# Router products per channel block behind the output projection, and experts on unnormed rows

**Profile.** One profiled execution on the slowest core, in us unless ns is written; L12 is line 12 of the kernel. 1 busy time (PEld: TensorE's weight loads), 2 busy tenths in 40 slices (PEclk: granted clock), 3 DMA queues, 4 the chain that ended last, 5 costly groups with the idle time before them and its releaser, 6 DMA issues. The chain is left out here.

```text
span 1420.0 us, 23706 instructions
## 1 busy us (share of the span) xinstructions
PE 1289.3 (91%) x10242; PEld 1003.8 (71%) x10242; DVE 491.3 (35%) x879; ACT 449.1 (32%) x773; POOL 132.4 (9%) x194
## 2 busy tenths in 40 slices
PE   3999999999999999889998874999999999999967
PEld 3999987788999987889998863644454444454425
DVE  6332243433356655813446739101010010100104
ACT  5432215333243565624554724110101101011002
POOL 2310000000222110101110120000000010000000
PEclk9999999999999999989999786999999999999996
DMA  5222228441352233231213664499999999999945
GB/s 207 90 90 90 74 106 327 179 178 60 128 178 88 81 97 138 70 104 53 61 52 110 251 217 184 181 391 429 431 431 430 432 431 430 429 430 431 429 174 142
DMA packets 65416, 313.66 MB, mean 221 GB/s; under 512 B 29730, under 2 KB 38306, under 8 KB 43059
## 3 DMA queue, kind: packets, MB, share of 16 engines
q1 hardware_dynamic: 63035, 308.27, 55.4%
q0 software_dynamic: 2304, 4.26, 0.8%
HBM read 295.80 MB, written 20.84 MB: 223 GB/s over the span
## 5 line engine op out<-in xcount | busy, mean ns | idle before, releaser
L838 PE MATMUL pp<-ht_h,w_h 128*128 128x260 f32 x1280 | 270.1, 292 | 9.7 <-DVE ht_l L1977 9.7
L838 PE MATMUL pp<-ht_h,w_l 128*128 128x260 f32 x1280 | 260.0, 285 | 0.0
L838 PE MATMUL pp<-ht_l,w_h 128*128 128x260 f32 x1280 | 259.8, 285 | 0.0
L838 PEld LDWEIGHTS pp<-ht_h,w_h 128*128 128x128 f32 x1280 | 199.8, 191 | 15.5 <-issue 13.9
L838 PEld LDWEIGHTS pp<-ht_l,w_h 128*128 128x128 f32 x1280 | 199.6, 191 | 0.0
L838 PEld LDWEIGHTS pp<-ht_h,w_l 128*128 128x128 f32 x1280 | 199.6, 191 | 0.0
L1861 DVE TENSOR_TENSOR w_l<-raw,w_h 128x2048 fp32r<-128x2048 f32 x52 | 121.2, 2330 | 101.5 <-ACT w_h L1357 101.4
L1013 PE MATMUL pp<-e_down,act_t 128*64 128x512 f32 x512 | 113.4, 595 | 19.3 <-ACT act_t L1682 17.4
L1003 PE MATMUL pp<-sel,h2p 104*128 104x128 bf16 x1920 | 112.6, 222 | 9.9 <-DVE sel L2359 9.9
L1357 ACT ACTIVATE w_h<-raw 128x2048 fp32r<-128x2048 f32 x52 | 99.6, 1915 | 63.3 <-PE pp L838 59.5
L1013 PE MATMUL pp<-e_up,xt 128*64 128x512 f32 x512 | 113.1, 594 | 4.8 <-DMA e_up<-in_w_up 4.7
(11 more groups left out here) (419 smaller groups left out, 1649.8 us busy)
## 6 DMA issues: line engine op xcount, KB each, us to landing
e_gate<-in_w_gate SPq DMA_DIRECT2D x16, 4096.0 KB, 19.8
e_down<-in_w_down SPq DMA_DIRECT2D x32, 2048.0 KB, 13.4
e_up<-in_w_up SPq DMA_DIRECT2D x16, 4096.0 KB, 22.6
raw<-in_w_blk SPq DMA_DIRECT2D x52, 1024.0 KB, 5.0
kv_ring<-in_cache_k SPq DMA_DIRECT2D x8, 1024.0 KB, 6.6
kv_ring<-in_cache_v SPq DMA_DIRECT2D x8, 1024.0 KB, 5.0
s_ring<-in_state_gdn SPq DMA_DIRECT2D x16, 512.0 KB, 5.6
yt<-y_rows SPq DMA_DIRECT2D x5, 832.0 KB
```

Of the source, the lines that this page charges most:

```text
L838: last = mm(dst, w_[:, k, cs], x_[:, k, ts], start=(k == 0 and q == 0), stop=(k == KD - 1 and q == 2))
```

**Old kernel.**

| what | us |
|---|---|
| median of three runs | 1420.27 |
| the profiled execution's own time | 1422.12 |
| its span in the trace | 1420.0 |
| TensorE busy in matmuls | 1289.3 |
| VectorE busy | 491.3 |
| ScalarE busy | 449.1 |
| expert matmuls (gate, up, down) | 112.6 + 113.1 + 113.4 |
| gathers by the one-hot matmul | 112.6 |
| chain that ended last: share of TensorE, of DMA | 20%, 18% |

**Task.**

```python
    x = x + (g_a * o_a + g_b * o_b + g_c * o_c) @ p['w_o']
    x = x + hier_moe(rmsnorm(x, p['norm_ffn']), p)
...
def hier_moe(h, p):
    ...
    grp_logits = (t @ p['w_router_group'] + p['b_router_group']).astype(F32)
    g_idx = jnp.argmax(grp_logits, axis=-1)
    exp_logits = (t @ p['w_router_expert'] + p['b_router_expert']).astype(F32)
    in_grp = jnp.take_along_axis(exp_logits, g_idx[:, None, None], axis=1)[:, 0]
    top_v, top_i = lax.top_k(in_grp, TOP_K)
    w_top = jax.nn.softmax(top_v, axis=-1) * p_g
    ...
    for gi in range(N_GROUPS):
        gate = jnp.einsum('td,edf->tef', t, p['w_exp_gate'][gi])
        up = jnp.einsum('td,edf->tef', t, p['w_exp_up'][gi])
        act = jax.nn.silu(gate) * up * combine[:, gi, :, None]
        y = y + jnp.einsum('tef,efd->td', act, p['w_exp_down'][gi])
```

**Patch.** The norm's root is a factor of a whole row. After the change the router's operands are made from `x1` times the norm's gain alone, per channel block and as each block is ready (`f_prep`), and the router products of a block (`r_mm`) stand between the output projection's tiles. The root is formed per row (`rstd_t`), multiplies the logits, and travels as three bf16 parts in the values that the selection gathers (`vals`, now 9 wide), so that the experts apply it to the gate's and the up's result. The first two projection tiles run together, block by block. The rows are turned by accumulating matmuls against the identity, and their high parts are subtracted in PSUM by a matmul with minus the identity (`h_sub`), so that ScalarE and VectorE only copy. The first pair's weights are asked for in another order and at other places.

```diff
+    out += [("sd_diag", 0), ("sd_diag", 1), ("w_r_split",), ("tile", WO_TILE, 0, 1), ("tile", WO_TILE + 1, 0, 1),
+            ("f_prep", 0), ("f_prep", 1)]
+    outers = {2: (0, 1), 3: (2,), 4: (3, 4), 5: (5, 6), 6: (7,)}
+    for k in range(2, KD):
+        out += [("tile", WO_TILE + k, 0, 1)] + ([("r_mm", 0)] if k == 2 else []) + ([("r_mm", k - 1)] if k < KD - 1 else [])
+        for i, h in enumerate(outers.get(k, ())):
+            out += [("sd_outer", h)] + ([("f_prep", k)] if i == 0 else []) + ([("sd_diag", h + 2)] if h + 2 < NH else [])
+    out += [("f_table",), ("f_prep", KD - 1), ("r_mm", KD - 2), ("h_in", 0, 0), ("r_mm", KD - 1), ("h_in", 0, 1), ("f_norm",),
+            ("router",)]
+    out += [("h_in", 1), ("h_sub", 0, 0), ("h_in", 2), ("h_sub", 0, 1), ("h_sub", 1, 0), ("h_sub", 0, 2), ("h_sub", 1, 1),
+            ("rank",), ("h_sub", 1, 2), ("h_in", 3), ("h_in", 4), ("h_sub", 0, 3), ("h_sub", 0, 4), ("h_sub", 1, 3),
+            ("h_sub", 1, 4), ("moe",), ("final",)]
...
 load_pair(0), SyncE:
-                    sp.wait_ge(x1_ready, KD)
-                    sp.dma_start(e_down[0][:], pair("w_down", e, 1)[:, 0]).then_inc(ed_loaded[0], 16)
-                    sp.wait_ge(router_mm, 1)
+                    sp.wait_ge(tile_mm, 2 * NBLK)
                 sp.dma_start(e_up[:], pair("w_up", e, 2)).then_inc(eu_loaded, 16)
...
+                else:
+                    sp.wait_ge(router_mm, 1)
+                    sp.dma_start(e_gate[:], pair("w_gate", e, 2)).then_inc(eg_loaded, 16)
+                    mmed(sp, ("f_norm",))
+                    mmed(sp, ("sd_outer", NH - 1))
+                sp.dma_start(e_down[0][:], pair("w_down", e, 1)[:, 0]).then_inc(ed_loaded[0], 16)
...
-                    if j == WO_TILE + 2:
-                        sp.dma_start(e_gate[:], pair("w_gate", 0, 2)).then_inc(eg_loaded, 16)
...
 TensorE:
+                elif e == "r_mm":
+                    pe.wait_ge(h_lo, 16 + k + 1)
+                    for q, (w_, x_) in enumerate(((w_r_h, hr_h), (w_r_l, hr_h), (w_r_h, hr_l))):
+                        for hf in range(2):
+                            last = mm(side_r[0:NG + NE, hf, 0:HALF], w_[:, k, :], x_[:, k, hf * HALF:(hf + 1) * HALF],
+                                      start=(k == 0 and q == 0), stop=(k == KD - 1 and q == 2))
...
+                elif e == "h_sub":
+                    i, t = ev[1:]
+                    pe.wait_ge((ht_hi, ht_mid)[i], t + 1)
+                    for a_ in range(2):
+                        last = mm(pp[H_UNIT[t]][0:TT, a_, :], minus_b[:], h2p[i][:, t, a_ * 512:(a_ + 1) * 512],
+                                  start=False, stop=True, skip_group_check=True)
...
 ScalarE, f_prep and router:
+                    fn(hr_h[:, k, :], x1[:, k, :], ACT.Copy, scale=param("norm_ffn", k)).then_inc(h_hi, 1)
+                    fn(x_res[:, k, :], x1[:, k, :], ACT.Square).then_inc(sq_ready, 1)
+                    fn(h2[:, k, :], x1[:, k, :], ACT.Copy, scale=param("norm_ffn", k)).then_inc(h_norm, 1)
...
+                    link(fn(rstd_t[:], pp[1][0:TT, 0, 0:NT], ACT.Ln, bias=const("eps", TT), scale=1.0 / D))
+                    fn(rstd_t[:], rstd_t[:], ACT.Exp, scale=-0.5).then_inc(rstd_ready, 1)
...
 experts:
-                        fn(sg[:], pp[1][:, 0, :], ACT.Silu).then_inc(silu_done, 1)
+                        fn(sg[:], pp[1][:, 0, :], ACT.Silu, scale=slot_r[j][:, 0:1]).then_inc(silu_done, 1)
-                        tt(act_r[:], pp[1][:, 1, :], sg[:], ALU.mult).then_inc(act_ready, 1)
+                        stt(act_r[:], pp[1][:, 1, :], slot_r[j][:, 0:1], sg[:], ALU.mult, ALU.mult).then_inc(act_ready, 1)
```

More of the change, by code:

```diff
@@ L207, in make_schedule @@
             out += after.get((j, p), [])
[L208 to L213, removed]
+    out += [("sd_diag", 0), ("sd_diag", 1), ("w_r_split",), ("tile", WO_TILE, 0, 1), ("tile", WO_TILE + 1, 0, 1),
[10 more added lines that the diff above has]
+            ("h_sub", 1, 4), ("moe",), ("final",)]
     return out
 SCHEDULE = make_schedule()
-SESSION = ("s_score", "s_value")
+SESSION = ("s_score", "s_value", "r_mm")
 CHAIN = ("ks", "qs", "tr", "ss", "au", "mt4", "tx4", "mt5", "tk", "tx5", "ot", "turn_v")
 EARLY = ("x_sumsq", "m_sumsq", "a_sumsq", "a_turn", "a_mix")
-ON_THREE = EARLY + ("s_score", "s_cols", "s_value", "s_back", "l2", "l2_s", "f_sum")
-ON_TWO = ("ba", "ba_turn", "cumsum", "p_score", "p_turn", "p_value", "rows", "sd_bcast")
-EITHER = ("kk", "kq", "s_norm", "sd_state", "sd_cols", "sd_ktok", "sd_utok", "sd_outer") + CHAIN
+ON_THREE = EARLY + ("s_score", "s_cols", "s_value", "s_back", "l2", "l2_s", "r_mm", "f_norm")
+ON_TWO = ("ba", "ba_turn", "cumsum", "p_score", "p_turn", "p_value", "rows", "sd_bcast", "sd_outer")
+EITHER = ("kk", "kq", "s_norm", "sd_state", "sd_cols", "sd_ktok", "sd_utok") + CHAIN
 def key(ev):
@@ L234 @@
     _k = key(_e)
-    if _e[0] not in ON_THREE + ON_TWO + EITHER or _k in UNIT or (_e[0] == "f_sum" and _e[1] < KD - 1):
+    if _e[0] not in ON_THREE + ON_TWO + EITHER or _k in UNIT:
         continue
@@ L405, in build_step @@
         x_res = place("x_res", [128, KD, T], "CQ")
-        y_sb = [place(f"y_sb{i}", [128, D], "RA", 10248 + i * D) for i in range(2)]
+        y_sb = [place(f"y_sb{i}", [128, D], "RA", i * D) for i in range(2)]
         mk = place("mk", [128, KD, NM], "MKV")
@@ L532, in build_step @@
         ht_part, ht_mid = sem("ht_part"), sem("ht_mid")
+        ht_sub = [sem(f"ht_sub{i}") for i in range(2)]
+        h_consts, rstd_parts, pair_ready = sem("h_consts"), sem("rstd_parts"), sem("pair_ready")
         lg_ready, lg_exp, hit_ready, rank_mm, rounds_set = (sem(n) for n in (
@@ L823, in tile @@
                     return
+                if j == WO_TILE:
+                    pe.wait_ge(psum_free[tile_unit(j + 1)], tiles_on_unit(tile_unit(j + 1), j + 1))
+                    for k in range(KD):
+                        pe.wait_ge(fin_lo, k + 1)
+                        for m in range(2):
+                            out, ws = pp[tile_unit(j + m)], slice(m * 128, (m + 1) * 128)
+                            for q, (w_, x_) in enumerate(((w1, mr_h), (w1, mr_l), (w2, mr_h))):
+                                for hf in range(2):
+                                    last = mm(out[:, hf, 0:HALF], w_[:, k, ws], x_[:, k, hf * HALF:(hf + 1) * HALF],
+                                              start=(k == 0 and q == 0), stop=(k == KD - 1 and q == 2))
+                            if k == KD - 1:
+                                last.then_inc(tile_mm, 1)
+                    return
                 cs = slice(i * 128, (i + 1) * 128)
@@ L1248, in _ @@
                     last.then_inc(side_mm, 1)
-                elif ev == ("f_sum", KD - 1):
-                    side = begin(ev)
-                    pe.wait_ge(f_summed, KD - 1)
-                    sum_once(side, h2[:, 0, :]).then_inc(fin_mm, 1)
+                elif e == "r_mm":
+                    k = ev[1]
+                    if k == 0:
+                        side_r = begin(key(ev))
+                        pe.wait_ge(small_lo, 2)
+                    pe.wait_ge(h_lo, 16 + k + 1)
+                    for q, (w_, x_) in enumerate(((w_r_h, hr_h), (w_r_l, hr_h), (w_r_h, hr_l))):
+                        for hf in range(2):
+                            last = mm(side_r[0:NG + NE, hf, 0:HALF], w_[:, k, :], x_[:, k, hf * HALF:(hf + 1) * HALF],
+                                      start=(k == 0 and q == 0), stop=(k == KD - 1 and q == 2))
+                    if k == KD - 1:
+                        last.then_inc(router_mm, 1)
+                elif e == "f_norm":
+                    pe.wait_ge(f_summed, KD - 1)
+                    pe.wait_ge(x1_ready, KD)
+                    for t in range(NT):
+                        last = mm(pp[1][0:TT, 0, t:t + 1], x_res[:, 0, t * TT:(t + 1) * TT], const("ones")[:, 0:1],
+                                  start=True, stop=True)
+                    last.then_inc(side_mm, 1)
                 elif e == "router":
-                    pe.wait_ge(wr_split, 1)
-                    pe.wait_ge(h_lo, 24)
-                    narrow(pp[0][0:NG + NE], w_r_h, w_r_l, hr_h, hr_l).then_inc(router_mm, 1)
                     pe.wait_ge(lg_t_ready, 1)
                     for t in range(NT):
-                        last = nc.tensor.transpose(pp[0][0:TT, 0, t * (NG + NE):(t + 1) * (NG + NE)],
+                        last = nc.tensor.transpose(pp[3][0:TT, 0, t * (NG + NE):(t + 1) * (NG + NE)],
                                                    lg_t[:, t * TT:(t + 1) * TT],
@@ L1262, in _ @@
                     last.then_inc(logits_mm, 1)
-                elif e == "h_turn":
-                    for t in range(ev[1], ev[2]):
-                        if t >= 3:
-                            pe.wait_ge(ht_lo, t - 2)
[L1267 to L1272, removed]
-                        last.then_inc(ht_mm, 1)
+                elif e == "h_in":
+                    t = ev[1]
```

(167 more changed lines are left out.)

135 lines of the change are left out of this document (75 added, 60 removed).

**Estimate beforehand.** It took a chain of waits up to the first gate matmul, then weight loading at 429 to 431 GB/s, as the bound. Saving 20 us behind the last tile plus 2 to 6 in the projection gave 24: 1396 us, range 1384 to 1409.

**After the run.** About level: a run takes 0.35% less time than it did.

The kernel takes 1417.07 us (median of 12 runs, 1414.3 to 1420.24) beside 1421.84 us before (12 runs, 1419.8 to 1425.12). The ratio is 0.9965, with a 95% interval of 0.9955 to 0.9975: 4.8 us faster, where 24 were forecast. The profiled execution took 1419.09 us with a span of 1417.3 us.

A forecast was written before the change was run, and what follows sets the result against it.

The forecast's parts named there:

- The steps behind the projection: Last projection tile to first gate matmul: 33 to 35 us instead of 54, so 20 us saved.
- the start of the selection: After the last tile: add, scaled copy, low part and last products 4 us, turning the logits 1.5.
- the rank and the last row tiles: After the hit mask: rank and last row tiles, still turned and split through TensorE, ScalarE and VectorE, 12 us.
- six of 2.3: Behind the last tile: six subtractions of about 2.3 us per pair of tiles, removed from the path.
- The projection stage: Output projection: shared merge wait and unqueued state loads, against 5 us of router products; 2 to 6 us net gain.
- Two tiles sharing the wait for the merge: In the projection: two tiles per block share the branch merge wait, 4.7 us of waits on its low part.
- The state loads: In the projection: state loads no longer queue behind a 4 MB gate load, the 19.47 us link.
- The first pair's weights: Up, gate and down begin at the last tile; up and gate take about 20 of 34 us, not binding.
- From the first gate matmul to the end: Experts: bringing the first gate matmul forward should move all 16 pairs and the end by as much.

**Why the prediction was wrong.**

The main cause of the measured outcome, 4.8 us faster where 24 were forecast: the change shortened the way from the last projection tile to the first gate matmul from 54.2 to 33.8 us, and lost 13.2 us of that in the projection itself. There the router's sums, open over all eight blocks, took one of two PSUM units from the state products (`sd_outer`), which then waited for each other on the one that was left. With only the second state product of each pair moved by half a tile, and everything else of the change kept, the kernel took 1402.78 us instead of 1417.07, and the projection 59.2 us instead of 73.1 (59.9 before the change).

- **The steps behind the projection.** The prediction counted 33 to 35 us for everything from the last tile to the first gate matmul; it took 33.8, and 34.3 in the run just named. This was right, also term by term: 5.2 us to the start of the selection (5.5 forecast), 5.8 from there to the hit mask (6), 13.0 for the rank and the last row tiles (12), 8.5 for the first gather (8), 1.2 for the copy (1). The forecast terms add to 32.5, a little under the range made of them. Two readings of the trace before were off, without weight in the sum: the selection took 8.1 us between the times named for it, not 7.8, and VectorE had ten subtractions of about 1.2 us in the chain, not six of 2.3.
- **The projection stage.** The prediction gave it 2 to 6 us of net gain; it came out 13.2 us longer. This is the step that failed. It counted the router products as TensorE time only (5 us; six blocks of about 0.7 us were in the stage) and overlooked what they hold. Their sums run over all eight channel blocks, so their unit is closed to others for the whole stage, and the change moves `sd_outer` in the kernel's lists from either unit to the other one alone. Three state products stood directly behind another and waited 2.95, 4.17 and 2.13 us for VectorE. With both units given back to the state products and the router products behind the last tile, the kernel took 1406.41 us and these waits were gone. Even with the pairs spread the stage was only 0.7 us shorter than before the change, so 2 to 6 us would have been too much even without these waits.
- **The size of the waits.** 9.2 us of waits cost about 14.5: the three tiles behind them took 7.18, 7.28 and 8.13 us instead of about 5.75, which adds 5.3 us. In the 8 us behind the last wait the mean granted clock was 0.66, between the levels of 1.2 and 2.4 GHz (0.5 and 1.00); from the third tile to the last it was 0.88, and 1.00 in the kernel with the second product of each pair moved. The Trainium skill says on its page "TensorE: Matmul & The Clock Gate", Part 1, that the throttled state is the default and that activity releases it. The trace agrees: the clock fell after TensorE had idled half of a 4 us stretch (842 to 846 us), and was full again (1.00) behind the tile that followed.
- **Two tiles sharing the wait for the merge.** The prediction booked the 4.7 us that TensorE waited for the merged branches as shared by the first two tiles. The change starts these two together, once both of their PSUM units are empty, so TensorE idled 12.0 us and then ran 13.26 us. They ended 13.5 us after VectorE had emptied the last tile ahead of the projection, where the second tile had ended 14.6 us after that before: 1 us won. With the two tiles one after the other again the kernel took 1416.19 us, about the same; there ScalarE split the third tile's weights late, and the tile started 2.4 us earlier only.
- **The state loads.** The prediction said that they would no longer queue behind the 4 MB gate load. That held: before, the gate load was asked for at 804.5 us and took 18.3 us, and a state load asked for at 805.9 landed after 19.47; this link is gone, and no wait of TensorE in the projection leads to a load. Before, two waits of 2.4 and 2.2 us stood behind it and the two tiles after them took 14.17 us, against 11.5 for two undisturbed ones: 7.2 us in all, which are gone after the change. That the projection could be as short as 59.2 us with the router products in it fits this, but no run puts the gate load back alone.
- **The first pair's weights.** The prediction let the up and gate weights start at the last tile and not bind. The gate weights were asked for at 864.7 us and took 20.4 us to land, so they were there about 10 us ahead of the first gate matmul at 895.08. This was right.
- **From the first gate matmul to the end.** The prediction let the end move as far as the first gate matmul. This held to 1.5 us: in the two profiles it was 4.2 us earlier there and 2.7 us at the end of the span; the last pair's down products took 8.78 us where they had taken 7.10.

**What to carry to other kernels.**

A product that is accumulated over a whole stage can cost more than its matmuls: it holds its PSUM banks from the first to the last, so look for who used them and whether that work now stands in line. Where only one buffer is left between TensorE and the engine that empties it, put other matmuls between two uses; here half a tile (2.9 us) was nearly enough and left 1.3 of 9.2 us. And when work is moved under a stage that is called TensorE-bound, read the lists that assign buffers in the diff as carefully as the instructions.

**What the runs showed of the hardware that was not expected.**

A short idle of TensorE can be paid twice: the waits of 2.1 to 4.2 us were followed by tiles that took 1.4 to 2.4 us more than the 5.75 us of an undisturbed one. The wait of 1.3 us that was left with the state products spread cost nothing beyond itself: the half tile behind it took 2.87 us like the others.

Profiles differ upstream of a change. The same emptying of the last tile ahead of the projection began at 784.41 us before, at 787.38 in the change's profile, and at 784.09 in the profile of the kernel with the moved state products, which is the same program as the change up to there. Each kernel has one profile, so whether this goes with the execution or with the kernel is not shown. Without a common event 3 us would have been laid on the change, as much as its whole gain in the span of 2.7 us.
